# Four changes at the stage borders, and the down-projection read out by ScalarE alone

**Profile.** The page is one execution under the profiler, slowest core; times in us unless marked ns, Lnnn a source line. Parts: engine busy times, 40 slices in busy tenths (PEclk is TensorE's granted clock), DMA queues, the critical chain, the costliest instruction groups (busy, mean ns, idle before and its releaser), DMA issues. The chain is left out here.

```text
span 2123.3 us, 29692 instructions
## 1 busy us (share of the span) xinstructions
PE 1981.7 (93%) x9598; PEld 1661.0 (78%) x9599; DVE 1540.8 (73%) x2089; ACT 786.9 (37%) x1064; POOL 1024.5 (48%) x686
## 2 busy tenths in 40 slices
PE   6999999999999999999999998999849999999970
PEld 6998888888888888888888887888738887877750
DVE  5998855998955998856998843555646668768664
ACT  4223343223342223343222242222235556557544
POOL 3446444546444445454546456333445556555540
PEclk9999999999999999999999999999869999999995
DMA  6323334433334333334333336446357879889958
GB/s 201 90 86 95 98 100 141 127 92 95 101 94 159 115 89 98 102 90 132 97 90 97 102 98 209 148 145 225 136 150 226 243 217 309 271 236 325 299 150 331
DMA packets 364644, 329.42 MB, mean 155 GB/s; under 512 B 22676, under 2 KB 330032, under 8 KB 364544
## 3 DMA queue, kind: packets, MB, share of 16 engines
q1 hardware_dynamic: 337616, 276.15, 40.8%
q0 software_dynamic: 17760, 34.43, 7.3%
q10 hardware_dynamic: 9168, 17.55, 2.2%
HBM read 286.34 MB, written 62.16 MB: 164 GB/s over the span
## 5 line engine op out<-in xcount | busy, mean ns | idle before, releaser
L521 POOL TENSOR_TENSOR w_lo<-raw,w_hi 128x1024 fp32r<-128x1024 f32 (+1 forms) x240 | 629.5, 2624 | 643.7 <-ACT w_hi L387 643.6
L173 PE MATMUL ps_mix<-h_hi,w_hi 128*128 128x512 f32 (+1 forms) x1696 | 630.7, 372 | 3.0 <-DVE h_lo L554 1.6
L174 PE MATMUL ps_mix<-h_lo,w_hi 128*128 128x512 f32 (+1 forms) x1696 | 627.2, 370 | 0.0
L175 PE MATMUL ps_mix<-h_hi,w_lo 128*128 128x512 f32 (+1 forms) x1696 | 627.1, 370 | 0.0
L572 DVE SCALAR_TENSOR_TENSOR acc<-u,conv_taps,acc 128x512 f32<-128x512 f32 x480 | 529.8, 1150 | 1.1
L173 PEld LDWEIGHTS ps_mix<-h_hi,w_hi 128*128 128x128 f32 x1696 | 319.6, 188 | 59.2 <-issue 3.8
L174 PEld LDWEIGHTS ps_mix<-h_lo,w_hi 128*128 128x128 f32 x1696 | 319.7, 188 | 55.1 <-issue 1.9
L175 PEld LDWEIGHTS ps_mix<-h_hi,w_lo 128*128 128x128 f32 x1696 | 319.6, 188 | 53.7
L387 ACT CAST w_hi<-raw 128x1024 fp32r<-128x1024 f32 (+1 forms) x241 | 242.1, 1005 | 230.8 <-PE ps_mix L175 228.6
L173 PE MATMUL ps_moe<-w_hi,xg_hi 128*128 128x512 f32 x392 | 159.8, 408 | 17.3 <-DVE xg_lo L1693 9.5
L1670 DVE TENSOR_TENSOR w_lo<-w_raw,w_hi 128x1024 fp32r<-128x1024 f32 x128 | 151.0, 1220 | 29.5 <-ACT w_hi L1619 27.7
(11 more groups left out here) (254 smaller groups left out, 2970.3 us busy)
## 6 DMA issues: line engine op xcount, KB each, us to landing
raw<-in_w_in SPq DMA_DIRECT2D x192, 512.0 KB, 3.7
w_raw<-in_w SPq DMA_DIRECT2D x128, 512.0 KB, 6.3
wd_raw<-in_w SPq DMA_DIRECT2D x32, 1024.0 KB, 8.2
raw<-in_w_sc_out SPq DMA_DIRECT2D x32, 256.0 KB, 2.8
raw<-in_w_conv_out SPq DMA_DIRECT2D x16, 512.0 KB, 3.3
merged<-m ACTq DMA_DIRECT2D x4, 2048.0 KB, 12.8
raw<-merged SPq DMA_DIRECT2D x16, 512.0 KB, 5.1
xt<-in_x SPq DMA_DIRECT2D x16, 512.0 KB, 6.1
```

Source lines behind the costliest of these rows:

```text
L173: pe.matmul(out, w_hi, x_hi, start=start, stop=False)
L174: pe.matmul(out, w_hi, x_lo, start=False, stop=False)
L175: return pe.matmul(out, w_lo, x_hi, start=False, stop=stop)
L521: pool.tensor_tensor(w_lo[s][:, 0:ks, :], raw[s][:, 0:ks, :], w_hi[s][:, 0:ks, :].bitcast(F32), ALU.subtract).then_inc(lo_made, 1)
```

**Starting point.**

| | us |
|---|---|
| time, median of 3 runs | 2120.28 (2117.91 to 2127.53) |
| the profiled execution | 2125.4 |
| its span | 2123.3 |
| TensorE busy in the span | 1981.7 (93%) |
| VectorE busy | 1540.8 (73%) |
| ScalarE busy | 786.9 (37%) |
| GpSimd busy | 1024.5 (48%) |
| TensorE busy in 1650 to 1900 | 245.44 of 250 |
| DMA share in 2085 to 2123 | 1.00, at 406 GB/s |

**Computes.**

```python
merged = ...                        # conv, pooling and short-conv branches, gated
h = h + merged @ w_out              # 1024 x 1024
hf = rmsnorm(h, norm_ffn)           # routing: one of 4 groups, then 2 of its 8 experts
...
def run_block(tok, e):              # 128 assignments of one expert
    xb = hf[tok]
    return (silu(xb @ w1[e]) * (xb @ w3[e])) @ w2[e]
y = segment_sum(out * buf_w, buf_tok)
h = rmsnorm(h + y, final_norm)      # the output, meta tokens dropped
```

**Patch.** Five things change. Two subtractions for the output projection's weights (`wo_lo`) move from GpSimd to VectorE. The index is loaded ahead of the store of the assignments' weights, which now waits for it. The turned rows of a block are handed over in two halves, with a semaphore count for each. ScalarE reads both banks of the down-projection in one instruction, VectorE none. The loads of the last stage are issued by SyncE at the end of the experts' stage, into memory of the experts' stage (from its slots of w13 on), as soon as GpSimd reports the last scatter landed; the last stage's own SyncE stream is gone.

```diff
-            sp.wait_ge(weigh, 6)
-            sp.dma_start(wts_v, y_weight[:, :, :]).then_inc(wts_stored, 16)
             for s in scattered:
                 sp.wait_ge(s, (NT // 2 + 1) * TOP_K * 16)
             sp.dma_start(index[:, :], table).then_inc(index_loaded, 16)
+            sp.wait_ge(weigh, 6)
+            sp.wait_ge(index_loaded, 16)
+            sp.dma_start(wts_v, y_weight[:, :, :]).then_inc(wts_stored, 16)
...
-            for n in range(BY_MIXER, SECOND_UNIT):
-                k = WO_UNIT.index(n)
-                pool.wait_ge(hi_made, n + 1)
-                pool.tensor_tensor(wo_lo[k][:, :], ...).then_inc(lo_made, 1)
...
+            for n in range(BY_MIXER, SECOND_UNIT):
+                k = WO_UNIT.index(n)
+                dve.wait_ge(hi_made, n + 1)
+                dve.tensor_tensor(wo_lo[k][:, :], ...).then_inc(lo_made, 1)
...
+class LastRows:
+    def __init__(self, nc, ctx, at, x2, final_norm):
+        self.at, self.x2, self.final_norm = at, x2.rearrange("(t p) n -> p t n", p=P), final_norm
+        self.rows = nc.alloc_sbuf_tensor_at("x_all", [P, NT, D], F32, offset=at)
+        self.gain = nc.alloc_sbuf_tensor_at("g_out", [P, D], F32, offset=at - 4 * D)
...
+    def load(self, sp):
+        for t in range(NT):
+            sp.dma_start(self.rows[:, t, :], self.x2[:, t, :]).then_inc(self.loaded[t], 16)
+            if t == 1:
+                sp.dma_start(self.gain[:, :], self.final_norm.unsqueeze(0).to_broadcast([P, D])).then_inc(self.gains, 16)
...
                     weights.load(sp, 2, p, pair * 2 + p)
+            sp.wait_ge(last_rows.all_stored, 1)
+            last_rows.load(sp)
...
             pool.wait_ge(w_gathered, last * 16 + 32)
-            pool.sem_inc(pool_waited, 1)
+            pool.sem_inc(last_rows.all_stored, 1)
...
             def x_high(b):
-                act.wait_ge(turned, b + (1 + CREDIT))
-                act.copy(x_hi[:, :, :].rearrange("p (a k) n -> p a (k n)", a=2), ps[:, 0:2, :]).then_inc(x_hi_done, 1)
+                for half in range(2):
+                    act.wait_ge(turned, b * 2 + (half + 1 + CREDIT))
+                    act.copy(x_hi[:, half * 4:half * 4 + 4, :].rearrange("p k n -> p (k n)"), ps[:, half, :]).then_inc(x_hi_done, 1)
...
-                act.activation(y_sb[:, bass.ds((b + 1) & 1, 1), 0:512], ps[:, 2, :], ACT.Copy,
-                               scale=w_rows[:, bass.ds((b + 3) & 3, 1)]).then_inc(y_read_act, 1)
+                act.activation(y_sb[:, bass.ds((b + 1) & 1, 1), :].rearrange("p o (q n) -> p (o q) n", q=2), ps[:, 2:4, :],
+                               ACT.Copy, scale=w_rows[:, bass.ds((b + 3) & 3, 1)]).then_inc(y_read, 1)
...
             def x_low(b):
-                dve.wait_ge(x_hi_done, b + 1)
-                dve.tensor_tensor(x_lo[:, :, :]..., ps[:, 0:2, :], x_hi[:, :, :]..., ALU.subtract).then_inc(x_read, 1)
-
-            def read_y(b):
...
-                dve.tensor_scalar(y_sb[:, bass.ds((b + 1) & 1, 1), 512:1024], ps[:, 3, :],
-                                  w_rows[:, bass.ds((b + 3) & 3, 1)], None, ALU.mult).then_inc(y_read_dve, 1)
+                for half in range(2):
+                    k = slice(half * 4, half * 4 + 4)
+                    dve.wait_ge(x_hi_done, b * 2 + (half + 1))
+                    dve.tensor_tensor(x_lo[:, k, :]..., ps[:, half, :], x_hi[:, k, :]..., ALU.subtract).then_inc(x_read, 1)
...
             def body(b, p, pair, new):
-                pe.wait_ge(x_read, b + 1)
                 for k in range(KD):
+                    if k % 4 == 0:
+                        pe.wait_ge(x_read, b * 2 + (k // 4 + 1))
...
-def finish(nc, x2, final_norm, out):
+def finish(nc, last_rows, out):
...
-        xt = sb("x_all", [P, NT, D])
-        ot = sb("o_all", [P, NT, D])
+        ot = [sb(f"o{t}", [P, D]) for t in range(14)]
...
-        @block.sync
-        def _(sp):
-            for t in range(NT):
-                sp.dma_start(xt[:, t, :], x2_v[:, t, :]).then_inc(x_loaded[t], 16)
```

More of the change, by code:

```diff
@@ L1144, in _ @@
             pool.sem_inc(m_lo_done, 1)
-            for n in range(BY_MIXER, SECOND_UNIT):
-                k = WO_UNIT.index(n)
-                pool.wait_ge(hi_made, n + 1)
-                pool.tensor_tensor(wo_lo[k][:, :], m_raw[n % RING][:, :, :].rearrange("p k n -> p (k n)"),
-                                   wo_hi[k][:, :].bitcast(F32), ALU.subtract).then_inc(lo_made, 1)
             pool.iota(no_one[:, :], [[0, NE * COLS]], base=TOP_K * T, channel_multiplier=1).then_inc(made, 1)
@@ L1337, in step @@
                     choose(g, s - 2)
+            for n in range(BY_MIXER, SECOND_UNIT):
+                k = WO_UNIT.index(n)
+                dve.wait_ge(hi_made, n + 1)
+                dve.tensor_tensor(wo_lo[k][:, :], m_raw[n % RING][:, :, :].rearrange("p k n -> p (k n)"),
+                                  wo_hi[k][:, :].bitcast(F32), ALU.subtract).then_inc(lo_made, 1)
             dve.wait_ge(made, 3)
@@ L1455, with experts @@
 MAX_BLOCKS = T * TOP_K // BLK + NE
-def experts(nc, ident, start, hf, weights, wts, x2):
+class LastRows:
[3 more added lines that the diff above has]
+        self.gain = nc.alloc_sbuf_tensor_at("g_out", [P, D], F32, offset=at - 4 * D)
+        self.loaded = [ctx.enter_context(nc.semaphore(f"x2_loaded{t}")) for t in range(NT)]
+        self.all_stored, self.gains = [ctx.enter_context(nc.semaphore(n)) for n in ("all_stored", "gains3")]
+    def load(self, sp):
[3 more added lines that the diff above has]
+                sp.dma_start(self.gain[:, :], self.final_norm.unsqueeze(0).to_broadcast([P, D])).then_inc(self.gains, 16)
+def experts(nc, ident, start, last_rows, hf, weights, wts, x2):
     index, more, first, recent, w_rows, w_at, place = (start.index, start.more, start.first, start.recent, start.w_rows,
@@ L1488, in experts @@
         sb("rows_of_start", [P, (start.end - nc.sbuf_base) // 4])
+        assert nc.sbuf_base == last_rows.at
         w13_hi, w13_lo = ([sb(f"w13_{h}{i}", [P, KD, 2 * DE], F32R) for i in range(2)] for h in ("hi", "lo"))
@@ L1500, in experts @@
             "up_done", "sig_done", "hid_ready", "hid_turned", "hid_hi_done", "hid_read"))
-        down_done, y_read_act, y_read_dve, y_free = map(sem, (
-            "down_done", "y_read_act", "y_read_dve", "y_free"))
+        down_done, y_read, y_free = map(sem, (
+            "down_done", "y_read", "y_free"))
         pool_waited = sem("pool_waited2")
@@ L1560, in gather @@
                 i = j % 2
-                pool.wait_ge(turned, b + (CREDIT - 1))
+                pool.wait_ge(turned, b * 2 + (CREDIT - 2))
                 pool.sem_inc(pool_waited, 1)
@@ L1575, in scatter @@
                 pool.sem_inc(y_free, 1)
-                pool.wait_ge(y_read_act, b + (CREDIT - 2))
-                pool.wait_ge(y_read_dve, b + (CREDIT - 2))
+                pool.wait_ge(y_read, b + (CREDIT - 2))
                 pool.sem_inc(pool_waited, 1)
@@ L1648, in body @@
                     for_next(split_d, p, pair)
-            act.sem_inc(y_read_act, CREDIT)
+            act.sem_inc(y_read, CREDIT)
             split_13(0, 0)
@@ L1679, in _ @@
             dve.sem_inc(hid_read, CREDIT)
-            dve.sem_inc(y_read_dve, CREDIT)
             dve.wait_ge(index_loaded, 16)
@@ L1691, in x_low @@
             def x_low(b):
-                dve.wait_ge(x_hi_done, b + 1)
-                dve.tensor_tensor(x_lo[:, :, :].rearrange("p (a k) n -> p a (k n)", a=2), ps[:, 0:2, :],
-                                  x_hi[:, :, :].rearrange("p (a k) n -> p a (k n)", a=2).bitcast(F32),
-                                  ALU.subtract).then_inc(x_read, 1)
-            def read_y(b):
-                dve.wait_ge(down_done, b + (1 + CREDIT))
-                dve.wait_ge(y_free, b + 3)
-                dve.wait_ge(w_gathered, b * 16 + 16)
-                dve.tensor_scalar(y_sb[:, bass.ds((b + 1) & 1, 1), 512:1024], ps[:, 3, :],
-                                  w_rows[:, bass.ds((b + 3) & 3, 1)], None, ALU.mult).then_inc(y_read_dve, 1)
+                for half in range(2):
+                    k = slice(half * 4, half * 4 + 4)
+                    dve.wait_ge(x_hi_done, b * 2 + (half + 1))
+                    dve.tensor_tensor(x_lo[:, k, :].rearrange("p k n -> p (k n)"), ps[:, half, :],
+                                      x_hi[:, k, :].rearrange("p k n -> p (k n)").bitcast(F32),
+                                      ALU.subtract).then_inc(x_read, 1)
             def body(b, p, pair, new):
@@ L1711, in body @@
                     for_next(split_13, p, pair, [SPLIT_13 - 1])
-                read_y(b)
                 dve.wait_ge(hid_hi_done, b + 1)
@@ L1721, in _ @@
             blocks(dve, body)
-            last = dve.value_load(first[0:1, NE + 1:NE + 2], min_val=0, max_val=MAX_BLOCKS)
-            read_y(last)
         @block.tensor
@@ L1729, in turn_from @@
                     last = pe.transpose(ps[:, k // 4, (k % 4) * P:(k % 4 + 1) * P], xg[:, i, k * P:(k + 1) * P], ident[:, :])
```

(41 more changed lines are left out.)

**After the run.** New time over old: 0.9955, so close to no change.

The changed kernel takes 2113.88 us, median of 11 runs (2109.44 to 2118.02), against 2123.31 us for the kernel before in the same comparison (11 runs, 2117.91 to 2127.53). The ratio is 0.9955, with a 95% interval of 0.9943 to 0.9968, so it is faster by 0.45%, or 9.4 us. The profiled execution has a span of 2114.2 us, against 2123.3.

The account below looks back on a forecast made before the run. The prediction took TensorE as the experts' stage's limit and the rows' load, norm and store as the last stage; 0 - 4.5 - 3 - 1.5 = -9 us gave 2111 us, 8 in 10 between 2104 and 2119.

Parts of the forecast that it names:

- The move of two subtractions from GpSimd to VectorE is worth nothing: Output projection's weights: moving the subtractions shortens no listed wait of TensorE, as nothing before waited for their result; 0 us.
- The index lands sooner, 4.5 us off: Border into the experts' stage: index loaded without the small store ahead on the queue; estimated 4.5 us off.
- The experts' stage gains 3 us net: Experts' stage: halves start xg_lo about 1 us earlier in 8 places, less ScalarE's and VectorE's added time; 3 us off.
- 0.6 us more a block: Experts' stage: ScalarE reads 1024 columns instead of 512 and makes two casts for one, ahead of the next expert's weight split.
- The strongest adverse case: Experts' stage: ScalarE's extra 0.6 us reaches TensorE in roughly 30 expert-changing blocks, +18 us, 2129 us; slower overall given 0.09.
- The last stage gains 1.5 us: Last stage: loads begin about 3.5 us sooner, but the end of compute comes only about 1.5 us earlier.
- give-back: Last stage: SyncE issues all loads before leaving the experts' stage, first square about 12.5 us after first load; most lost.
- From the first square on the compute paces the tiles, at 1.80 us: Last stage: after the first square compute sets the pace at 1.80 us a tile, 27 us for fifteen; stores follow.

**Why the prediction was right, and where two of its steps were not.**

The forecast of 2111 us (2104 to 2119) held: the time was 2113.88 us. That 9.4 us came where 9 were forecast is in part luck: the experts' stage gave less than forecast and the last stage more.

**The main cause of the outcome** is two borders where all engines stood waiting for a transfer. Putting the index's load ahead of the small store gave 5.1 us: with only that order undone the kernel took 2119.33 us. Issuing the last stage's loads before the engines leave the experts' stage gave 4.9 us: with only that undone it took 2120.48 us. In the experts' stage two parts cancel. Handing the turned rows over in halves shortens it by 6.9 us where VectorE still reads one bank (495.11 to 488.22 us from the first transposes to the last read-out). The read-out by ScalarE alone takes that back: with VectorE reading its bank again and all else as changed the kernel took 2107.23 us, ratio 0.9914 (0.9901 to 0.9928), 8.7 us less than the changed kernel's ratio gives (6.7 by the plain medians).

- *The move of two subtractions from GpSimd to VectorE is worth nothing.* The trace bears it out: no wait of TensorE for them was listed before, and the routing's last `place` (the last result that the table of the index needs) comes at 1542.43 us instead of 1542.92. It was not run alone.
- *The index lands sooner, 4.5 us off.* Right in mechanism and size. The landing went from 8.7 to 2.7 us after issue, TensorE's first wait fell by 4.8 us. With the order undone alone the landing took 10.0 us.
- *The experts' stage gains 3 us net: about 1 us for each of 8 waits for xg_lo (VectorE's low part of the turned rows), less what ScalarE's longer read costs.* This step failed. The halves' side was near: with the short read waits for xg_lo fell from 9.5 to 2.7 us and the stage by 6.9. The other side, "0.6 us more a block" for ScalarE, was taken as mostly slack, some 5 us in the whole stage, and it is not. ScalarE's read stands ahead of its cast of hid_hi (the high part of the hidden values that the down-projection takes) and of the next expert's weights. A read of 1.11 us in place of 0.69 made existing waits longer. The stage got 1.1 us longer in the two traces, or 0.9 shorter if taken to the last scatter's issue; either way the 3 us are missing. With VectorE reading its bank again it was 8.0 us shorter, 2.9 of it less idle time and 5.1 less busy time for the same 2274 matmuls. With ScalarE's own half cut in five instructions, 1.29 us in all, it was 5.0 us longer again and the kernel took 2116.03 us. That run brought the idle time back and not the busy time, so ScalarE's time is shown as the cause of the first only. Of the busy time some 3 us are two more falls of TensorE's clock to 1.2 GHz, which the forecast did not have; what brought them is not shown. The strongest adverse case, in which the extra time falls through to TensorE in every change of expert, was thus nearer to the truth in kind, at about half of its 18 us.
- *The last stage gains 1.5 us, as SyncE's issuing gives most of the early start back.* Right that there is a give-back, wrong in its size. By the forecast's own terms the last square starts only 0.5 us earlier (3.5 us sooner, then 12.5 and 27 us, against 2114.68 before), so 1.5 was not added up. What was measured: the start came about 5 us sooner instead of 3.5 (the first load follows the end of the last scatter's issue by 4.9 us, and by 10.0 with the loads put back alone). From first to last square it took 28.5 us instead of 33.2, and from the last square to the end 6.2 instead of 8.6, as the last stores no longer share the DMA with loads. The give-back was 2.0 us in the trace of the changed kernel (45.17 to 47.15 us from first load to the end), and 0.5 to 1.0 in four traces of other kernels with the same early loads. From the last scatter's issue to the end 56.5 us became 53.6, a gain of 2.9, and 52.2 to 52.5 in those four.
- *From the first square on the compute paces the tiles, at 1.80 us.* It did, at 1.81. With only four loads early the first square came 5.06 us after the first load instead of 12.39, but the stretch to the end shrank only from 47.15 to 45.1 us, as loads and stores together then filled the DMA.

The parts undone one at a time do not add up to the whole: 5.1, 4.9 and, for the halves, 2.8 us less 8.7 make 4.1 us of gain where 9.4 were measured. Most of the gap is that the halves' worth hangs on the read: 2.8 us is their value beside the long read (2116.61 us with whole rows), 6.9 beside the short one, by the traces. With 6.9 in its place the parts make 8.2 us. The kernel with halves, both borders and the short read bears this out: its ratio of 0.9914 is a gain of 18.3 us, where 5.1, 4.9 and 6.9 make 16.9. Each term still carries an uncertainty of some 3 to 4 us, and the move of the two subtractions was not run alone. So 8.7 us is the value of this read in this kernel, not a price of the instruction.

**What to carry to other kernels.**

Look at a border where all engines stand still for the transfer that they wait for: what is ahead of it on its queue, and whether it has to be issued behind the border at all. An engine that is 38% busy can still have no slack at the point where its result is needed, so cost an added instruction by what stands behind it in its program. Where two parts of a change touch the same chain of engines, try each with and without the other: here the halves were worth 6.9 us or 0.8, by who did the read. The best kernel of this record is the one with the halves and without the read. Before the issuing of loads is moved ahead of a border, count the issuing engine's own time, because the border waits for it.

**What was not expected of the hardware.**

- Leaving a stage in which GpSimd has issued indirect DMAs took long: with the loads behind the border 10.0 us passed from the end of the last scatter's issue to the first load, with the loads ahead of it 4.9. At the first border of the kernel, where GpSimd had issued none, the next stage's first cast started at 1295.92 us, 0.50 us after ScalarE's last instruction of the mixer ended. At the second border, where it had issued indirect DMAs too, the first cast came 4.9 and 5.0 us after the end of the last issue, before and after the change. What in those 5 us is GpSimd's was not tried.
- Waits of TensorE of nearly the same length had different sequels. In the experts' stage of the changed kernel its clock fell to 1.2 GHz after waits of 1.49, 1.91 and 2.17 us and stayed at 2.4 GHz after one of 1.90; in another run it stayed after one of 2.35. So the length of the one wait does not decide. A last down-projection in which it fell started its twelve matmuls over 4.19 us instead of 2.67.
- A 512-column read with scale took ScalarE 0.69 us and a 1024-column read 1.11, so by these two nearly 0.3 us of each does not depend on the columns (an estimate); the 512 columns in five instructions took 1.29 us.
- A 256 KB load behind a store of 2048 eight-byte pieces landed 8.7 and 10.0 us after its issue, and 2.7 without the store ahead. Its own 2 KB packets took 488 and 559 ns on average behind the store, 114 without.
